# Reordered loads, roundings and rests around the chunked RWKV-7 recurrence of a hybrid decoder block

## What was changed

The loads of the memory rows wait for chunk 0's solved blocks to land; the ring units of chunks 1, 4 and 6 are issued behind the landed spread blocks of that chunk. In chunk 1 VectorE takes the rests of the memory rows and of their weights ahead of (or right behind) the wait for solved blocks, and ScalarE does the low-rank inputs of chunk 3's keys first. In chunk 7 four masked products become two wide ones, and the gate and bonus products move from `finish` into the merges. In `finish` and `close` the rounding of the output projection's units, the copies and the rests stand in another order. In chunk 6 the copy `keep_h` goes ahead of a memory add.

```diff
--- before.py
+++ after.py
@@ -396,6 +396,7 @@
                 spread_blocks(sp, t, 0, raw_blocks)
                 gather_blocks(sp, t, 0, solved_blocks)
                 sp.wait_ge(multiplied, len(UNITS))
+                sp.wait_ge(t.gathered, SPREAD)
                 mem_rows.load(sp)
 
             @block.tensor
@@ -1188,7 +1189,7 @@
 FIN_DVE = ("keep_h", "entered", "state_sum", "state")
 CLOSE_PE = ("means", "variances", "spread")
 CLOSE_ACT = ("centred_sq", "roots")
-CLOSE_DVE = ("bonus_v", "with_bias", "bonus_gated", "gates_gained", "centred", "gained", "inv_std", "inv_rows", "normed0", "written0", "normed1", "written1")
+CLOSE_DVE = ("bonus_v", "with_bias", "bonus_gated", "gates_gained", "centred", "inv_std", "inv_rows", "gained", "normed0", "written0", "normed1", "written1")
 
 OWN_STEPS = {PREP_PE: ("gates", "bonus"), PREP_ACT: ("gates", "bonus"), PREP_DVE: ("key_r", "bonus_rk"),
              FIN_PE: ("outputs",), FIN_ACT: ("keep_y",),
@@ -1209,7 +1210,7 @@
     some = tuple(s for s in some if s not in absent.get(steps, ()))
     if chunk in EARLY and steps is PREP_DVE:
         some = some[:2] + some[4:6] + some[2:4] + some[6:]
-    if chunk <= len(EARLY) and steps is PREP_ACT:
+    if chunk <= len(EARLY) + 1 and steps is PREP_ACT:
         some = ("loras", "key_roots") + some[2:]
     return some
 
@@ -1702,6 +1703,8 @@
         self.act_prep(c, "loras")
         if c == len(EARLY):
             pe.wait_ge(t.v_kept, len(EARLY))
+        if c == len(EARLY) + 1:
+            self.act_prep(c, "key_roots")
         for f in range(RT):
             s = slice(f * P, (f + 1) * P)
             decay = mm(bank[:, 6, s], t.lora[HALVES[0], 0, :], t.w2[HALVES[0], s], start=True, stop=True)
@@ -2065,8 +2068,7 @@
     def loras(self, c):
         nc, act, k, t, bank, copy, fn = self.nc, self.act, self.k, self.t, self.t.bank, self.nc.scalar.copy, self.nc.scalar.activation
         if c:
-            act.wait_ge(t.prep_dve, before(PREP_DVE, c))
-            self.pe_prep(c - 1, "turn_k")
+            self.pe_prep(c - 1, "rate_logits")
         if c == LAST:
             fn(t.lora[:, 1, :], t.g_lo, ACT.Sigmoid)
         fn(t.lora[0:64, 0, :], t.lo[0:64, c, 0, :], ACT.Tanh)
@@ -2159,16 +2161,16 @@
              bank[:, 4:6, 0:RT * RN].rearrange("p e (n i) -> p e n i", i=RN)).then_inc(t.fin_act, 1)
 
     def finish(c):
-        keep_w(c)
+        tail.round_out(act, 0)
         act.wait_ge(t.core_pe, at(CORE_PE, f"left{LEVELS[-1]}_b", c))
         gla_rows.round(act, 0)
-        keep_u(c)
+        keep_w(c)
         gla_rows.round(act, 1)
         tail.open_roots(act)
-        for n in range(2):
-            tail.round_out(act, n)
+        keep_u(c)
         act.wait_ge(t.fin_pe, at(FIN_PE, "outputs", c))
         copy(t.y[:, :, :], t.flat(1)).then_inc(t.fin_act, 1)
+        tail.round_out(act, 1)
 
     def close(c):
         act.wait_ge(t.close_dve, at(CLOSE_DVE, "centred", c))
@@ -2184,6 +2186,8 @@
         def pe(name):
             act.wait_ge(t.core_pe, at(CORE_PE, name, c))
 
+        if c == 1:
+            keys.loras(nxt)
         if after is not None:
             keys.keep_n(after)
         if prev is not None:
@@ -2202,7 +2206,7 @@
         if c == 0:
             memory.norm_scale(act, 0)
         if nxt is not None:
-            if c:
+            if c > 1:
                 keys.loras(nxt)
         if prev is not None:
             keep_u(prev)
@@ -2396,9 +2400,8 @@
         first, second = gram_banks(c, n)
         grams = t.bank[:, first:second + 1, :]
         if c == LAST:
-            for e in range(2):
-                tt(t.rb[n][:, e, :], grams[:, e, RN + P:RN + 2 * P], const["up_incl"], ALU.mult)
-                tt(t.rk[n][:, e, :], grams[:, e, RN + 2 * P:RN + 3 * P], const["up_incl"], ALU.mult)
+            for dst, col in ((t.rb[n], RN + P), (t.rk[n], RN + 2 * P)):
+                tt(dst, grams[:, :, col:col + P], masks(const["up_incl"], 2), ALU.mult)
         tt(t.gm[c % HELD][:, 2 * n:2 * n + 2], grams[:, :, 0:RN + P], masks(const["grams"], 2), ALU.mult).then_inc(t.gram_dve, 1)
         if n == RH // 2 - 1:
             self.pack(c)
@@ -2440,14 +2443,14 @@
         own_close = lambda name: dve.wait_ge(t.close_dve, at(CLOSE_DVE, name, c))
         dve.wait_ge(t.close_pe, at(CLOSE_PE, "means", c))
         stt(out=y, in0=t.flat(0), scalar=-1.0 / RN, in1=y, op0=ALU.mult, op1=ALU.add).then_inc(t.close_dve, 1)
-        own_close("centred")
-        dve.wait_ge(t.close_act, at(CLOSE_ACT, "centred_sq", c))
-        tt(y, y, t.gates[:, :, :], ALU.mult).then_inc(t.close_dve, 1)
+        tail.rest_out(dve, 1)
         dve.wait_ge(t.close_act, at(CLOSE_ACT, "roots", c))
         recip(t.yinv, t.yroot).then_inc(t.close_dve, 1)
         own_close("inv_std")
         nc.vector.tensor_copy(t.inv_rows[:, :, :].rearrange("p f t -> p (f t)").rearrange("p (h i) -> p h i", i=RN),
                               wide(t.yinv, RN)).then_inc(t.close_dve, 1)
+        tt(y, y, t.gates[:, :, :], ALU.mult).then_inc(t.close_dve, 1)
+        own_close("gained")
         dve.wait_ge(t.close_pe, at(CLOSE_PE, "spread", c))
         for n in range(2):
             two = slice(2 * n, 2 * n + 2)
@@ -2496,15 +2499,15 @@
         if after is not None:
             keys.grams(after)
         if c == 1:
+            memory.rest_h(dve)
             keys.unpack(c)
+            memory.rest_w(dve, 0, 0)
         turn_left(0)
-        if c == 1:
-            memory.rest_h(dve)
         if c == LAST:
             memory.wide_rest(dve, 0)
-        elif c:
+        elif c > 1:
             memory.rest_w(dve, c - 1, 0)
-        else:
+        elif c == 0:
             memory.norm_rstd(dve)
         if nxt is not None:
             keys.roots(nxt)
@@ -2517,6 +2520,8 @@
                 if nxt is not None:
                     keys.unit_keys(nxt)
                     keys.keys(nxt)
+                if c == LAST:
+                    gate_bonus(c)
                 if prev is not None:
                     leave(prev)
             for g in "ab":
@@ -2541,14 +2546,15 @@
                     memory.norm_gain(dve, 0)
                 if nxt is not None:
                     keys.decays(nxt)
-        if 0 < c < LAST:
+        if 0 < c < LAST - 1:
             memory.add(dve, c - 1, 1)
         keep_h(c)
+        if c == LAST - 1:
+            memory.add(dve, c - 1, 1)
         if c == 0:
             memory.norm_gain(dve, MC - 1)
 
-    def finish(c):
-        enter(c)
+    def gate_bonus(c):
         own_close = lambda name: dve.wait_ge(t.close_dve, at(CLOSE_DVE, name, c))
         bonus, gates = t.bonus[:, :, :], t.gates[:, :, :]
         dve.wait_ge(t.prep_act, at(PREP_ACT, "bonus", c))
@@ -2560,9 +2566,11 @@
         tt(bonus, bonus, gates, ALU.mult).then_inc(t.close_dve, 1)
         own_close("bonus_gated")
         tt(gates, gates, wide(par["rwkv_ln_g"], P), ALU.mult).then_inc(t.close_dve, 1)
+
+    def finish(c):
+        enter(c)
+        tail.rest_out(dve, 0)
         gla_rows.rests(dve)
-        for n in range(2):
-            tail.rest_out(dve, n)
 
     nc.vector.memset(t.state[:, :, :], 0.0).then_inc(t.zeroed, 1)
     dve.wait_ge(t.zeroed, 1)
@@ -2603,10 +2611,9 @@
                 units = 0
                 for c in range(1, NC):
                     more = 2 if c == 1 or c % 2 == 0 else 0
-                    if c == 1:
-                        ring.load(sp, units, units + more)
                     spread_blocks(sp, t, c, raw_blocks)
-                    if c > 2:
+                    if c != 2 and more:
+                        sp.wait_ge(t.spread, SPREAD * (c + 1))
                         ring.load(sp, units, units + more)
                     gather_blocks(sp, t, c, solved_blocks)
                     if c == 2:
```

## The computation

```python
def rwkv7_mixer(z, ...):
    z = z + (token_shift(z) - z) * mu
    r, k, v, w_lo, a_lo, g_lo = _split(z, RWKV_COLS)
    ...
    # per head: S_t = S_{t-1} diag(w_t) + (S_{t-1} a_t) b_t^T + v_t k_t^T ; y_t = S_t r_t
    y = rwkv7_scan(r_h, w_h, k_h, v_h, -kk, kk * a_h)
    mean = jnp.mean(y, axis=-1, keepdims=True)
    var = jnp.mean(jnp.square(y - mean), axis=-1, keepdims=True)
    y = (y - mean) * lax.rsqrt(var + RWKV_LN_EPS) * ln_g.reshape(H, N) + ln_b.reshape(H, N)
    bonus = jnp.sum(r_h * k_h * r_k, axis=-1, keepdims=True) * v_h
    return (y + bonus).reshape(B, T, RWKV_WIDTH) * g

def hybrid_layer(x, mem, ...):
    z = rms_norm(x, norm_mix_g) @ w_in
    o_gla, o_rwkv = gla_mixer(...), rwkv7_mixer(...)
    x = x + jnp.concatenate([o_gla, o_rwkv], axis=-1) @ w_out
    k, v = jnp.split(rms_norm(mem, norm_mem_g) @ wkv, 2, axis=-1)
    x = x + memory_cross_attention(rms_norm(x, norm_mem_x_g), k, v, ...)
    x = x + swiglu_ffn(rms_norm(x, norm_ffn_g), w_gate_up, w_down)
    return rms_norm(x, norm_final_g)
```

## Where the time went without the edit

| | before |
|---|---|
| time, median of 3 runs | 638.66 us (633.47 to 687.24) |
| profiled execution, its own time | 637.2 us |
| its span, slowest core (core 3) | 635.4 us (cores: 624.1 to 635.4) |
| mean granted TensorE clock, core 3 | 0.970 |
| TensorE busy | 595.1 us (94%) |
| VectorE busy | 421.3 us (66%) |
| ScalarE busy | 355.0 us (56%) |
| GpSimd busy | 123.5 us (19%) |
| moved by DMA | 80.66 MB, mean 127 GB/s |

### One profiled run, no edit

The page is one execution under the profiler, slowest core; times in us unless marked ns, Lnnn a source line. Parts: engine busy times, 40 slices in busy tenths (PEclk is TensorE's granted clock), DMA queues, the critical chain, the costliest instruction groups (busy, mean ns, idle before and its releaser), DMA issues.

```text
span 635.4 us, 14759 instructions; the slowest of 8 cores (624.1 to 635.4 us)
## 1 busy us (share of the span) xinstructions
PE 595.1 (94%) x6346; PEld 518.5 (82%) x6346; DVE 421.3 (66%) x590; ACT 355.0 (56%) x518; POOL 123.5 (19%) x275
## 2 busy tenths in 40 slices
PE   4999999999999997989999999999979999999994
PEld 3889899989788886878999998888857886888883
DVE  4354774344696856766776866863476857998894
ACT  4566654233544636736666557533264767877772
POOL 1430000000000361761445382806000000000000
PEclk9899999999999997959999999999997999999998
DMA  8603532114122115103004103200534999999950
GB/s 238 210 2 82 135 102 65 33 34 105 62 66 69 42 34 184 14 6 144 11 10 142 18 9 92 66 11 9 201 132 182 310 306 356 318 332 340 343 228 33
DMA packets 35122, 80.66 MB, mean 127 GB/s; under 512 B 19905, under 2 KB 21106, under 8 KB 28274
## 3 DMA queue, kind: packets, MB, share of 16 engines
q1 hardware_dynamic: 35058, 79.72, 39.4%
HBM read 78.14 MB, written 1.57 MB: 125 GB/s over the span
## 4 chain that ended last, share of the span: by engine, by line
PE 72%; DMA 8%; DVE 7%; POOL 5%; ACT 4%; issue 3%; SPq 1%; POOLq 0%; DVEq 0%; ACTq 0%
PE banks L653 13%; PE banks L2909 6%; PE banks L1372 5%; PE banks L2914 4%; PE banks L545 3%; PE banks L3001 3%; POOL shared L2269 3%; DMA consts<-solved_blocks 2%; POOL shared L2266 2%; PE banks L437 2%; PE banks L450 2%; PE banks L2018 2%; PE banks L1423 2%; PE banks L1975 2%; DMA raw_blocks<-consts 2%
## 5 line engine op out<-in xcount | busy, mean ns | idle before, releaser
L2266 POOL TENSOR_TENSOR shared<-shared 64x14 f32<-64x14 f32 (+6 forms) x112 | 39.5, 352 | 276.1 <-DMA shared<-raw_blocks 267.9
L653 PE MATMUL banks<-proj_h_hi,proj_w_hi 128*128 128x512 f32 (+1 forms) x184 | 68.4, 372 | 0.0
L653 PE MATMUL banks<-proj_h_hi,proj_w_lo 128*128 128x512 f32 (+1 forms) x184 | 67.2, 365 | 0.0
L653 PE MATMUL banks<-proj_h_lo,proj_w_hi 128*128 128x512 f32 (+1 forms) x184 | 67.2, 365 | 0.0
L718 ACT CAST proj_w_hi<-proj_w 128x512 fp32r<-128x512 f32 x52 | 29.6, 619 | 60.7 <-PE banks L653 39.0
L3177 DVE TENSOR_TENSOR tail_w_lo<-ring,tail_w_hi 128x2048 fp32r<-128x2048 f32 x21 | 48.0, 2289 | 7.1 <-ACT tail_w_hi L3052 7.1
L3177 DVE TENSOR_TENSOR tail_w_lo<-tail_ring,tail_w_hi 128x2048 fp32r<-128x2048 f32 x19 | 43.1, 2286 | 3.2 <-ACT tail_w_hi L3052 3.2
L2269 POOL TENSOR_TENSOR shared<-shared 64x14 f32<-64x14 f32 (+6 forms) x112 | 43.0, 384 | 8.8
L3052 ACT CAST tail_w_hi<-ring 128x2048 fp32r<-128x2048 f32 x21 | 40.0, 1911 | 7.8 <-PE banks L2914 4.6
L3052 ACT CAST tail_w_hi<-tail_ring 128x2048 fp32r<-128x2048 f32 x19 | 36.3, 1910 | 6.9 <-PE banks L2914 3.5
L936 DVE TENSOR_TENSOR proj_w_lo<-proj_w,proj_w_hi 128x512 fp32r<-128x512 f32 x48 | 31.0, 686 | 13.0 <-ACT proj_w_hi L718 13.0
(11 more groups left out here) (496 smaller groups left out, 1695.0 us busy)
## 6 DMA issues: line engine op xcount, KB each, us to landing
ring<-in_units SPq DMA_DIRECT2D x33, 1024.0 KB, 9.9
tail_ring<-in_units SPq DMA_DIRECT2D x20, 1024.0 KB, 11.4
proj_w<-in_w_in SPq DMA_DIRECT2D x14, 512.0 KB, 3.5
proj_w<-in_w_in SPq DMA_DIRECT2D x24, 256.0 KB, 4.7
z_rwkv<-in_x SPq DMA_DIRECT2D x8, 512.0 KB, 11.4
mem_rows_tok<-in_mem SPq DMA_DIRECT2D x2, 512.0 KB, 10.1
consts<-in_consts SPq DMA_DIRECT2D x1, 514.0 KB, 13.6
raw_blocks<-consts SPq DMA_DIRECT2D x8, 64.0 KB, 2.5
```

The source lines that it names most:

```text
L653: mm = nc.tensor.matmul(bank[:, u, h, 0:width], a[:, kt, :], b[:, kt, cols], start=(kt == 0 and m == 0), stop=(kt == KD - 1 and m == 2))
L2266: tt(product, y[:, above, j:j + 1].to_broadcast(shape), y[:, j:j + 1, after].to_broadcast(shape), ALU.mult).then_inc(t.solving, 1)
```

## Forecast, written ahead of the run

TensorE was taken to bound the kernel, so only its waits around chunks 0 and 1 and in the close could be won: 2 + 2.7 + 4.7 + 3 = 12.4 us, giving 626 us, range 616 to 636 us.

## Measured

The edit saved 1.1% of the run time.

Over 20 runs each, the kernel after took a median of 633.88 us (626.96 to 641.87) and the kernel before 640.36 us (633.47 to 687.24). The ratio is 0.9886 with a 95% interval of 0.9857 to 0.9916, so the change made the kernel 1.1% faster: 7.3 us of 640.36, with an interval of 5.4 to 9.2 us. The profiled execution of the kernel after took 639.72 us, more than the median, so its slowest core is read here only for where the low clock lies; waits are read on core 2. Executions slowed by a lower clock on one die, or over 1.5% slower than the kernel's fastest, are left out of the ratios and of the averages over executions, but the profiled executions of the kernel after and of two experiments (the close alone, the kernel without the wait) are such ones.

A forecast was written before the change was run, and what follows sets the result against it.

The forecast's parts named there:

- The first front term: Front, chunk 0: its gather, with no load behind it, lands about 4 us sooner; 2 us counted as memory rows leave later.
- The memory rows: Front, chunk 0: they leave 3 to 4 us later, but without ring units beside them land about 2 us sooner.
- The second front term: Chunk 1: inputs of the keys and weights' rests move ahead of waits of 1.43 and 1.29 us; 2.7 us counted.
- The close term: Close: TensorE's 4.67 us wait for the outputs' copy, behind two roundings on ScalarE, goes; 4.7 us counted.
- The clock term: Lower-clock stretches after both groups of waits cost 6.8 and 4.7 us; 3 us of these 11.5 counted as won.
- The tail: End of the kernel, which streams weights: should only shift, no gain counted.
- Chunk 1's spread: Front, chunk 1: its spread also gets shorter; no separate size given.

## Afterwards

### Why the prediction had the direction and the close right and the front wrong

**Main cause.** The change made the kernel 7.3 us faster because chunk 7's `finish` and `close` no longer hold TensorE: before, it stood 4.67 us for ScalarE's copy of the outputs and ran at the low clock for 3.4 to 10.2 us around that wait on each of the eight cores. With the new order of `finish` and `close` alone in the kernel before, the ratio was 0.9875 (0.9834 to 0.9916), against 0.9886 (0.9857 to 0.9916) for the whole change. The front alone (the later memory rows and ring units and chunk 1's order) had 1.0002 (0.9960 to 1.0044).

**The sum.** The prediction was 12.4 us won and 626 us; measured were 7.3 us (5.4 to 9.2) and 633.88 us. That lies within the stated range of 616 to 636 us, but not every term held. The term that failed is the front's: 2 us from the earlier landing of chunk 0's solved blocks and 2.7 us from two waits in chunk 1. The front alone brought no measurable time. What is left of the sum, 4.7 us for the close and 3 us for the clock, is 7.7 us, and the close alone measured 8.0 us (5.4 to 10.6).

**The first front term: chunk 0's gather, 2 us.** The gather was expected to land about 4 us sooner with no load issued behind it. That was read from one core. Before, it took 7.2 to 9.0 us on cores 0, 3, 4 and 6, but 2.3 to 3.0 us on the four others, with the same loads behind it; after, it took 2.3 to 2.6 us on all eight. So four cores won some 5 to 6 us of gather and four almost nothing; what makes it slow on some cores was not found. The memory rows, expected some 2 us sooner, had landed at 238.0 to 240.5 us on all cores, against 243.5 to 244.1 us on the four slow ones before and 236.2 to 237.3 us on the others, where they now came later. The prediction saw that they would leave later and that ScalarE needs them, and cut 4 us down to 2 us. It missed where the new wait stands: in the DMA queue's program ahead of the end of a block, where all engines meet. TensorE's wait there grew from 0.8 to 1.1 us to 2.4 to 3.1 us on the eight cores. Chunk 0's Gram mask, which needs the solved blocks, held TensorE for 3.2 to 4.3 us on cores 0, 3, 4 and 6 before, but for at most 0.3 us on the four others. Taking the wait out of the kernel after left the ratio to the kernel before at 0.9881 (0.9809 to 0.9953). Moving it, with the memory rows' loads, behind the end of the block gave 0.9923 (0.9880 to 0.9967), with 2.8 to 3.5 us waited for a ScalarE copy on seven cores instead. Chunk 0 needs the solved blocks, the memory rows and ScalarE's squares of them in one stretch of some 10 us; each order tried moved the wait between them.

**The second front term: chunk 1's waits, 2.7 us.** Both waits, 1.43 us for ScalarE's low-rank inputs and 1.29 us for VectorE's rests of the memory weights, went, but the gain was smaller than their length. The first was on all eight cores before, and after there are 0.7 to 0.8 us ahead of the merges in its place on all eight. The second was 2.7 to 3.0 us on cores 2, 5 and 7 and absent on cores 0, 1, 4 and 6: three of the four cores that had not waited for the Gram mask in chunk 0 waited longest here. From the start to chunk 2's removal product (the first product of its state update), with half of each low stretch taken off, the median core took 314.5 to 315.9 us in four kernels with the front of before, 314.5 us with the front alone and 313.5 us after. So both front terms together were worth some 1 to 2 us at full clock instead of 4.7 us, and these did not show in the time.

**The close term, 4.7 us.** The wait that was read, 4.67 us ahead of the means, was 4.7 us on all eight cores and went in full: from chunk 7's removal product to the means it took 13.5 us before and 8.7 us after. The reason given, ScalarE's copy behind two roundings, is right for the means but left out the next engine in the chain. With ScalarE's order alone, the means came just as early, but VectorE was in two rests of 2.28 us each and had centred the outputs only 3.1 us after the means had ended (they ended at 459.35 us, VectorE began at 461.80 us); from the removal product to the output projection it was 20.1 us, against 23.1 us before and 15.6 us with both engines' orders. From the means to the output projection the mean went from 9.6 to 6.9 us, which is the clock's: with half of each low stretch taken off it was 6.5 us before and 6.9 us after. The Trainium skill, "PSUM — Partial Sum Buffer", section "Engine vs sequencer instructions", says that the queues of ScalarE and VectorE are strictly first in, first out. By that rule a rest issued ahead of a dependent step is served first however long that step's input has been ready, and this trace agrees (2.44 us of TensorE's wait).

**The clock term, 3 us.** The prediction counted it once for both places, and the whole change won 0.6 us: a core lost 13.5 us to the low clock before and 12.9 us after, in the mean of 20 and 11 executions (standard errors 0.3 and 0.7 us, so this is no more than scatter). In the close the loss went, and the front gave some of it back. With the close's order alone the loss was 9.7 us (6 executions): half of the low stretches between 345 and 500 us is 4.5 us per core in the profiled execution before and nothing with this order. That is why this order is worth 8.0 us in time while span times clock gives 3.9 us (611.8 us against 615.7 us). With the front alone the loss was 14.6 us (9 executions), 1.1 us more than before and hardly beyond scatter; the kernel after lost 3.2 us more than the close alone (standard errors 0.7 us each) while it won 2.1 us at full clock. In the profiled executions the low stretch of chunk 1 came back in chunk 2, from 298 us on; but with the close alone two of eight cores were low from 296 or 302 us on too. So the front's changes are not needed for that stretch, and that they make it more frequent is argued from these means, not shown: nothing here tells how.

The Trainium skill, "TensorE: Matmul & The Clock Gate", section "What's actually happening", says that a block that watches how busy TensorE has been sets the clock, and that there are two levels. The clock record of this trace has 1.0 and 0.5 alone, which are 2.4 and 1.2 GHz. But core 3 was busy for 23.20 of the 24 us from 296 to 320 us, with a granted clock of 0.58. What sorts the cores of the kernel after is TensorE's idle time from 290 to 300 us: 0.6 to 1.6 us on the five that fell, 0.4 us on the three that did not. With the front alone it was 1.1 to 3.5 us on the five that fell and 0.2 to 0.7 us on the others. It does not sort them all: without the wait ahead of the memory rows one core fell at 296 us with the same 0.4 us. What decides stays open.

**What was not in the sum.** In chunk 6 a copy stood behind an add that waited for TensorE, and TensorE waited 1.1 us for the copy. The prediction did not count that wait. The swap alone took the stretch between two removal products from 26.5 to 25.3 us; the whole change took it to 24.9 us. That the total came out within the range in spite of the front is in part luck: this uncounted gain stood in for some of the missing one.

**What held.** The tail took 149.3 to 149.4 us before and 149.3 to 149.8 us after, from the output projection on: it only shifted, as said. Chunk 1's spread got shorter, as said: its first transfer took 3.9 to 6.5 us before and 3.4 to 4.1 us after. No run showed a slowdown from the ring units' later issue, though none changed it alone.

### What to carry to other kernels

A wait put ahead of a load can be paid by every engine that meets the issuing queue later (here 2.4 to 3.1 us instead of 0.8 to 1.1 us), so look first for the end of a block or any other meeting point behind it. When an engine is taken off the path, ask which in-order engine is next in the chain and what it has queued ahead of the dependent step; here, from chunk 7's removal product to the output projection, ScalarE's order alone gave 3.0 us and ScalarE's with VectorE's 7.5 us. Read a wait on several cores before counting it, and compare spans times granted clock when cores of one execution differ by more than the change is worth.

### What the runs showed of the hardware that was not expected

The low stretches are long and come late. In the kernel after, the first begins at 235 to 237 us on all eight cores and lasts 6.8 to 20.5 us. The five cores where it lasted 17.1 us or more had a second one that began at 298 to 301 us and lasted 10.2 to 20.5 us; the three where it lasted 6.8 to 10.2 us had none. The other kernels do not keep to this: with the memory rows issued behind the end of the block, cores with a first stretch of 6.8 us had a second one of 13.7 to 20.5 us.

The cores of one execution of the kernel after lie between 614.9 and 637.9 us, 23.0 us apart, while span times clock puts all eight between 608 and 611.3 us. The slowest core sets the time, so for a change of this size the clock of one core decides as much as the change does.

One small transfer took two very different times with the same loads issued behind it: chunk 0's gather of 64 KB landed after 2.3 to 3.0 us on four cores and after 7.2 to 9.0 us on the four others, and which cores were slow changed from one profiled execution to the next (0, 3, 4 and 6 before; 1, 3, 5 and 6 with the close alone). With no load behind it, it landed after 2.3 to 2.6 us on all eight.
